# DeltaNet turns: weight splits in two pieces at later parts, and the identity added by VectorE

**Profile.** The page is one execution under the profiler, slowest core; times in us unless marked ns, Lnnn a source line. Parts: engine busy times, 40 slices in busy tenths (PEclk is TensorE's granted clock), DMA queues, the critical chain, the costliest instruction groups (busy, mean ns, idle before and its releaser), DMA issues. The chain is left out here.

```text
span 3105.6 us, 50344 instructions
## 1 busy us (share of the span) xinstructions
PE 2652.8 (85%) x15405; PEld 2517.3 (81%) x15405; DVE 1875.3 (60%) x3581; ACT 1169.4 (38%) x1975; POOL 750.8 (24%) x1341
## 2 busy tenths in 40 slices
PE   2469999999998888988898898897898888888697
PEld 2458999999897878877787788896887788787697
DVE  3888888888744455565556556335556565555533
ACT  1033333333324334434443443323443443444322
POOL 3212222222111033133323322103323322331211
PEclk9999999999998899999999999998999999999699
DMA  9546666666532311111111111332111111111042
GB/s 240 192 181 240 228 235 232 228 229 232 206 135 81 136 65 62 68 61 61 61 68 62 67 61 64 133 124 106 61 67 61 61 65 66 61 64 54 4 156 94
DMA packets 115614, 362.82 MB, mean 117 GB/s; under 512 B 29072, under 2 KB 31248, under 8 KB 114640
## 3 DMA queue, kind: packets, MB, share of 16 engines
q1 hardware_dynamic: 69408, 252.74, 23.1%
q0 software_dynamic: 21280, 87.44, 8.1%
q10 hardware_dynamic: 24848, 21.82, 2.7%
HBM read 346.22 MB, written 15.73 MB: 117 GB/s over the span
## 5 line engine op out<-in xcount | busy, mean ns | idle before, releaser
L438 PE MATMUL bank<-h_hi,w_hi 128*128 128x384 f32 x2576 | 1000.0, 388 | 47.9 <-DVE h_lo L1110 33.2
L406 DVE TENSOR_TENSOR w_lo<-raw,w_hi 128x1024 fp32r<-128x1024 f32 x418 | 529.7, 1269 | 632.4 <-ACT w_hi L398 591.8
L440 PE MATMUL bank<-h_hi,w_lo 128*128 128x384 f32 x2576 | 885.5, 344 | 0.0
L439 PE MATMUL bank<-h_lo,w_hi 128*128 128x384 f32 x2576 | 883.9, 343 | 0.0
L398 ACT ACTIVATE w_hi<-raw 128x1024 fp32r<-128x1024 f32 x418 | 440.3, 1056 | 482.3 <-PE bank L440 450.1
L438 PEld LDWEIGHTS bank<-h_hi,w_hi 128*128 128x128 f32 x2576 | 502.4, 195 | 71.2 <-issue 45.5
L439 PEld LDWEIGHTS bank<-h_lo,w_hi 128*128 128x128 f32 x2576 | 503.8, 196 | 13.5 <-issue 7.2
L440 PEld LDWEIGHTS bank<-h_hi,w_lo 128*128 128x128 f32 x2576 | 499.1, 194 | 0.0
L1075 DVE SCALAR_TENSOR_TENSOR ada_terms<-raw_ada,cond_rows 128x1024 f32<-128x1024 f32 x256 | 312.7, 1222 | 13.9 <-DMA raw_ada<-in_late 9.5
L438 PE MATMUL bank<-y_hi,w_hi 128*128 128x384 f32 x768 | 264.4, 344 | 32.6 <-DVE y_lo L1180 22.3
L1516 POOL CAST inv_x<-inv_x 128x128 fp32r<-128x128 f32 x576 | 181.7, 349 | 378.1 <-DVE inv_x L1344 360.9
(11 more groups left out here) (201 smaller groups left out, 3886.4 us busy)
## 6 DMA issues: line engine op xcount, KB each, us to landing
raw<-in_stream SPq DMA_DIRECT2D x482, 512.0 KB, 3.3
raw_ada<-in_late POOLq DMA_DIRECT2D x128, 512.0 KB, 3.6
x_kept<-y POOLq DMA_DIRECT2D x2, 3072.0 KB, 9.8
y<-x_kept POOLq DMA_DIRECT2D x2, 3072.0 KB, 10.9
bias<-in_rpb ACTq DMA_DIRECT2D x16, 256.0 KB, 7.2
S<-in_state ACTq DMA_DIRECT2D x16, 256.0 KB, 2.6
out_state_out<-s_out ACTq DMA_DIRECT2D x16, 256.0 KB, 2.0
y<-in_x ACTq DMA_DIRECT2D x1, 3072.0 KB, 18.7
```

Of the source, the lines that this page charges most:

```text
L406: nc.vector.tensor_tensor(w_lo[:, mk % SPLIT_SLOTS, :], raw[:, raw_n % RAW_SLOTS, :], w_hi[:, mk % SPLIT_SLOTS, :].bitcast(F32), ALU.subtr ...
L438: nc.tensor.matmul(bank[:, 0:T], w_hi[:, slot, w], hi[:, kt, :], start=kt == 0, stop=False)
L439: nc.tensor.matmul(bank[:, 0:T], w_hi[:, slot, w], lo[:, kt, :], start=False, stop=False)
L440: last = nc.tensor.matmul(bank[:, 0:T], w_lo[:, slot, w], hi[:, kt, :], start=False, stop=kt == KT - 1)
```

**Timings so far.**

| what | value |
|---|---|
| median of 3 runs (lowest to highest) | 3107.52 us (3105.05 to 3108.42) |
| the profiled execution: its time, its span | 3107.15 us, 3105.6 us |
| mean granted TensorE clock | 0.948 |
| busy: PE, DVE, ACT, POOL | 2652.8, 1875.3, 1169.4, 750.8 us |
| w_hi splits (L398), busy, mean of one | 418, 440.3 us, 1056 ns |
| w_lo splits (L406), busy, mean of one | 418, 529.7 us, 1269 ns |
| VectorE idle before w_lo, most of it for w_hi | 632.4 us, 591.8 us |
| TensorE idle before the transposes at L777, for POOL inv_x | 106.1 us |
| TensorE idle before the off products at L786, for DVE inv_cross | 88.6 us |

**Computes.**

```python
def deltanet_mix(h, w_in, conv_w, ...):
    proj = h @ w_in
    qkv = jax.nn.silu(short_conv(proj[..., :DN_CONV_WIDTH], conv_w))
    ...
def chunk_gated_delta(q, k, v, g, beta, s0):
    ...
    a_mat = (jnp.where(strict, jnp.einsum('bhnid,bhnjd->bhnij', kb, k) * decay, 0.0)
             + jnp.eye(DN_CHUNK, dtype=jnp.float32))
    rhs = jnp.concatenate([v * beta[..., None], kb * jnp.exp(gc)[..., None]], axis=-1)
    sol = lax.linalg.triangular_solve(a_mat, rhs, left_side=True, lower=True, unit_diagonal=True)
    ...
```

**Modification.** In DeltaNet turns each split is made in two pieces of 512 columns: w_hi at parts 1 and 2 of a half, w_lo at parts 3 and 5, where both were whole at part 0. The count in `hi_ready` goes up by two for a half. In the other phases the splits stay whole and where they were. The identity is added to `inv_c` by VectorE, behind `both` and ahead of `masked`, and GpSimd starts with the first operand.

```diff
--- before.py
+++ after.py
@@ -182,6 +182,7 @@
 
 
 TAPS_AT = 4 * FILL
+HI_AT, LO_AT = (1, 2), (3, 5)
 DN_PARTS = [("part", k, f) for k in range(12) for f in range(FILL)]
 DN_CHAIN = [item for _, item in _chain]
 DN_PLAN = merge(_chain, DN_PARTS)
@@ -388,24 +389,30 @@
             raw_n = n + ahead * per + kk
             return raw_n, m + k
 
-        def split_hi(act, phase, turn, k):
+        def piece_of(piece):
+            return slice(0, HALF) if piece is None else slice(piece * HALF // 2, (piece + 1) * HALF // 2)
+
+        def split_hi(act, phase, turn, k, piece=None):
 
             raw_n, mk = split_place(phase, turn, k)
             _, _, per, split, _, _ = pos[phase]
             act.wait_ge(raw_full[raw_n % RAW_SLOTS], 16 * (raw_n // RAW_SLOTS + 1) + turn * (16 * per // RAW_SLOTS))
             if mk >= SPLIT_SLOTS:
                 act.wait_ge(s["halves_done"], mk - SPLIT_SLOTS + 1 + turn * split)
-            nc.scalar.activation(w_hi[:, mk % SPLIT_SLOTS, :], raw[:, raw_n % RAW_SLOTS, :], ACT.Copy)\
-                .then_inc(s["hi_ready"], 1)
-
-        def split_lo(dve, phase, turn, k):
+            w = piece_of(piece)
+            nc.scalar.activation(w_hi[:, mk % SPLIT_SLOTS, w], raw[:, raw_n % RAW_SLOTS, w], ACT.Copy)\
+                .then_inc(s["hi_ready"], 2 if piece is None else 1)
+
+        def split_lo(dve, phase, turn, k, piece=None):
 
             raw_n, mk = split_place(phase, turn, k)
             split = pos[phase][3]
-            dve.wait_ge(s["hi_ready"], mk + 1 + turn * split)
-            nc.vector.tensor_tensor(w_lo[:, mk % SPLIT_SLOTS, :], raw[:, raw_n % RAW_SLOTS, :],
-                                    w_hi[:, mk % SPLIT_SLOTS, :].bitcast(F32), ALU.subtract)\
-                .then_inc(consumed[raw_n % RAW_SLOTS], 1)
+            w = piece_of(piece)
+            dve.wait_ge(s["hi_ready"], 2 * mk + (1 if piece == 0 else 2) + turn * (2 * split))
+            i = nc.vector.tensor_tensor(w_lo[:, mk % SPLIT_SLOTS, w], raw[:, raw_n % RAW_SLOTS, w],
+                                        w_hi[:, mk % SPLIT_SLOTS, w].bitcast(F32), ALU.subtract)
+            if piece != 0:
+                i.then_inc(consumed[raw_n % RAW_SLOTS], 1)
 
         def operands_ready(pe, phase, k, part):
 
@@ -791,7 +798,7 @@
                     for u in range(4):
                         mm = nc.tensor.transpose(bank[:, u * P:(u + 1) * P], g["x1"][:, u, :].bitcast(F32), K["ident"])
                 elif name == "res":
-                    wait_steps(pe, turn, ring_free(f"{name}_{c}"), ("act", f"turned_{c}"), ("pool", f"plus_one{c}"))
+                    wait_steps(pe, turn, ring_free(f"{name}_{c}"), ("act", f"turned_{c}"), ("dve", f"plus_one{c}"))
                     for u in range(4):
                         mm = nc.tensor.matmul(bank[:, u * P:(u + 1) * P], g["c"][:, u, :], g["turned"][:, u, :],
                                               start=True, stop=True)
@@ -954,8 +961,9 @@
 
                 for item in DN_PLANS[phase]:
                     what, arg = item[0], item[1] if len(item) > 1 else None
+                    if what == "part" and item[2] in HI_AT:
+                        split_hi(act, phase, turn, arg + LOOKAHEAD, HI_AT.index(item[2]))
                     if what == "part" and item[2] == 0:
-                        split_hi(act, phase, turn, arg + LOOKAHEAD)
                         if arg in (2, 4, 6, 8):
                             j = arg // 2 - 1
                             bank = tile_done(act, phase, turn, j)
@@ -1239,8 +1247,8 @@
 
                 for item in DN_PLANS[phase]:
                     what, arg = item[0], item[1] if len(item) > 1 else None
-                    if what == "part" and item[2] == 0:
-                        split_lo(dve, phase, turn, arg + LOOKAHEAD)
+                    if what == "part" and item[2] in LO_AT:
+                        split_lo(dve, phase, turn, arg + LOOKAHEAD, LO_AT.index(item[2]))
                     elif what == "squares" and next_head is not None:
 
                         wait_steps(dve, turn, ("pool", "g_mask2", True))
@@ -1295,6 +1303,9 @@
                         wait_steps(dve, turn, ("dve", f"c{c}"), ("pool", "y1", True))
                         done("dve", f"both{c}", nc.vector.tensor_tensor(
                             inv["both", c][:], inv["c", c][:, 0:2, :], inv["c", c][:, 2:4, :], ALU.add))
+                        wait_steps(dve, turn, ("dve", f"both{c}"))
+                        done("dve", f"plus_one{c}", nc.vector.tensor_tensor(
+                            inv["c", c][:], inv["c", c][:], K["ident"].unsqueeze(1).broadcast_to([P, 4, P]), ALU.add))
                         both = decay[c][:].rearrange("p (d v) i -> p d v i", d=2)
                         done("dve", f"masked{c}", nc.vector.tensor_tensor(
                             both, both, gram[:, 1, :, :].unsqueeze(2).broadcast_to([P, 2, 2, P]), ALU.mult))
@@ -1486,14 +1497,12 @@
                         square_qk(pool, turn, ("pe", "applyB"))
                         mask_steps(pool, turn, ("pe", "applyB"))
                     elif what == "gram":
-                        ident = K["ident"].unsqueeze(1).broadcast_to([P, 4, P])
                         first = consts[:, CONSTS.index("first"):CONSTS.index("first") + 2, :]\
                             .rearrange("p v (b t i) -> p (v b) t i", t=2, i=2)
 
 
-                        wait_steps(pool, turn, ("dve", f"both{arg}"), ("pool", "y1", True))
-                        done("pool", f"plus_one{arg}", nc.gpsimd.tensor_tensor(inv["c", arg][:], inv["c", arg][:], ident, ALU.add))
-                        wait_steps(pool, turn, ("pool", f"plus_one{arg}"))
+                        wait_steps(pool, turn, ("dve", f"plus_one{arg}"), ("pool", "y1", True))
+                        lone()
                         for right in range(2):
                             side = inv["x1", arg][:, 2 * right:2 * right + 2, :].rearrange("p v (b t i) -> p (v b) t i", t=2, i=2)
                             i = nc.gpsimd.tensor_tensor(side, starting(inv["c", arg], right), first, ALU.mult)
```

**Outcome.** Faster: a run takes 4.8% less time than it did.

The kernel after takes 2956.95 us as the median of 4 runs (2951.04 to 2961.48), the kernel before 3106.61 us (3105.05 to 3108.42). The ratio is 0.9517, 95% interval 0.9498 to 0.9536: 149.7 us faster.

What follows compares the result with a forecast made beforehand. TensorE was taken to bound the DeltaNet turns, standing still where inversion steps were late. Gains of 65 (split), 40 (identity) and 27 (clock) less 30 (new waits), about 102 us, gave 3005 us, range 2950 to 3065.

Steps and rivals of the forecast that it cites:

- the first wait: TensorE's wait for VectorE's inv_cross in the DeltaNet turns: 88.6 us over the whole run, at most 1.3 us each.
- Nothing holds a step up: With split pieces at parts 1, 2 and 3, 5, no inversion step is held more than about 0.7 us; 65 us gained.
- ScalarE's w_hi itself waits for the weight slot: At a half's first part, w_hi waits for the weight slot while VectorE's w_lo stands 2.10 us for w_hi.
- the pieces help: Splits made in pieces at parts 1, 2 and 3, 5 hold no step up by more than about 0.7 us.
- w_lo waits no more: In pieces at later parts of a half, VectorE's w_lo should no longer wait for w_hi, 2.10 us before.
- The identity's move, 40 us: Identity from GpSimd (1.64 us) to VectorE (0.69 us): chunk 2's operand about 2.6 us sooner a turn, over 15 filled turns.
- The clock, 27 us: A TensorE gap near 2 us may spare the granted clock's fall: 3.7 us a turn, 55 in all, half counted.
- The 30 us set against it, for new waits: Loss of 30 us where split pieces and VectorE's extra work fall on other steps.
- the way to the other side (3125 us): VectorE late: 3 x 0.69 us lie fully on each of 16 gram chains, pieces merely move cross waits; slower 0.05.

**Why the prediction was right on the direction and the first wait, and short by 48 us.**

The forecast was 3005 us, in a range of 2950 to 3065; 2956.95 us was measured, 149.7 us faster than before where 102 had been counted. The main cause is VectorE's place in line. At each half's first part its w_lo stood for a w_hi that ScalarE had not made yet (2.10 us at the border that was looked at), and the inversion and normalization steps queued behind it, so TensorE waited 88.6 us for inv_cross (the result of the cross step) and 19.6 us for dn_qk (the normalized q and k). With w_lo alone moved to part 3, whole, and the identity on VectorE, the kernel took 2955.9 us, and both waits were gone. They were gone too, at 2977.3 us, with the whole w_lo left at the first part but made one half later, when its w_hi was there: so it was the standing that cost, not the 1.23 us of the operation.

- **"Nothing holds a step up" after the move of the split: right, and sized too small.** The forecast took three quarters of the 88.6 us, 65 us. All of it went, and 19.6 us for dn_qk that had not been counted, 108.2 us together. With the splits alone changed the kernel took 2977.3 us, 127 us faster.
- **That ScalarE's w_hi itself waits for the weight slot: at few borders.** At the border that was looked at TensorE had ended the half that frees the slot at 1457.35 us, and ScalarE began w_hi at 1457.88, behind the copy of an inversion transpose in its own order. Over two turns it stood idle for the slot before 4 of 24 w_hi, 14.7 us in all. That VectorE stood for w_hi holds all the same.
- **That the pieces help: not so.** The forecast gave as a reason that a piece holds a step up by 0.7 us at most. With both splits whole, at parts 1 and 3, the kernel took 2952.4 us, no slower than with pieces; with pieces at part 0 it took 3073.9 us. Pieces are not free: two of ScalarE take 2 x 634 ns where a whole one takes 1059 ns, two of VectorE 2 x 748 ns for 1225 ns, both off the path.
- **That w_lo waits no more: right for most.** VectorE's idle time for w_hi fell from 591.8 to 254.1 us; 174.8 us of that is before the whole splits of the other phases, which were not changed.
- **The identity's move, 40 us: this term missed.** The forecast put the identity step at 0.69 us on VectorE for 1.64 on GpSimd, which was right (692 ns for 1616 ns in the mean), and had the first operand of the third chunk (chunk 2, counted from 0) ready 2.6 us sooner in each of 15 turns, all of it saved. TensorE's wait ahead of level 1 fell by 13.6 us only, from 106.1 to 92.5; the move alone made the kernel 21 us faster, 10.2 us of it in that wait. One turn before, and one after (gram: VectorE's first step of a chunk; L1499 and L1508: GpSimd's operand; L777 and L784: TensorE's transposes that read it):

```profile
1424.10 0.49 PE L692 MATMUL bank<-dn_qk 128*128 128x128 f32 x2 [1.51 <-DVE dn_qk L1276]
...
1428.28 0.69 DVE L1283 TENSOR_TENSOR gram<-bank,consts 128x512 f32<-128x512 f32 x1
...
1433.65 2.31 POOL L1499 TENSOR_TENSOR inv_x<-inv_c,consts 128x256 fp32r<-128x256 f32 x2
...
1434.58 0.68 DVE L1283 TENSOR_TENSOR gram<-bank,consts 128x512 f32<-128x512 f32 x1
...
1439.16 1.44 POOL L1499 TENSOR_TENSOR inv_x<-inv_c,consts 128x256 fp32r<-128x256 f32 x2
...
1440.65 0.69 PE L777 MATMUL bank<-consts,inv_x 128*128 128x128 f32 x2 [2.28 <-POOL inv_x L1499]
```

```profile
1393.64 0.39 PE L699 MATMUL bank<-dn_qk 128*128 128x128 f32 x2
...
1398.33 1.25 DVE L412 TENSOR_TENSOR w_lo<-raw,w_hi 128x512 fp32r<-128x512 f32 x1
1399.49 0.68 DVE L1291 TENSOR_TENSOR gram<-bank,consts 128x512 f32<-128x512 f32 x1
...
1402.89 1.70 POOL L1508 TENSOR_TENSOR inv_x<-inv_c,consts 128x256 fp32r<-128x256 f32 x2 [2.71 <-DVE inv_c L1307]
...
1403.32 0.69 DVE L1291 TENSOR_TENSOR gram<-bank,consts 128x512 f32<-128x512 f32 x1
...
1404.64 0.69 PE L784 MATMUL bank<-consts,inv_x 128*128 128x128 f32 x2 [2.55 <-POOL inv_x L1508]
...
1407.00 2.06 POOL L1508 TENSOR_TENSOR inv_x<-inv_c,consts 128x256 fp32r<-128x256 f32 x2 [2.41 <-DVE inv_c L1307]
...
1409.12 0.69 PE L784 MATMUL bank<-consts,inv_x 128*128 128x128 f32 x2 [1.87 <-POOL inv_x L1508]
```

  Counted in us from the turn's dn_qk transposes on TensorE (1424.10 before, 1393.64 after), these rows give:

  | | second chunk, before and after | third chunk, before and after |
  |---|---|---|
  | VectorE begins gram | 4.18, 5.85 | 10.48, 9.68 |
  | GpSimd's operand is ready | 11.86, 10.95 | 16.50, 15.42 |
  | TensorE comes to it | 8.43, 8.45 | 14.27, 13.61 |
  | TensorE waits | 3.49, 2.55 | 2.28, 1.87 |

  The third chunk's operand came 1.1 us sooner, not 2.6. The w_lo of 2.29 us is gone from ahead of its gram step, but two of VectorE's identity steps (2 x 0.69 us) and a piece of w_lo (1.25 us) have come there. And of the 1.1 us TensorE's wait fell by 0.4 only, for it comes 0.7 us sooner itself, having waited less for the second chunk. The forecast had left out the piece, and had reckoned as if TensorE's arrival stayed.
- **The clock, 27 us: the condition was wrong, the sign right.** It was argued that a gap near 2 us might spare the fall to the lower level. The longest gaps of the turn looked at were 2.55 and 1.87 us and the granted clock fell all the same, in every turn; it was low for 10.2 us a turn before, and for 10.2 and 6.8 us in turn after. Summed in steps of 1 us over two turns, each step weighted by how far its granted clock lay below 1.00, TensorE was busy 7.10 us a turn at the lower level before and 6.06 after. At half speed that is a gain of about 0.5 us a turn, 8 us in all (an estimate, half of the difference times 15). With the identity alone moved the clock was low for 6.8 us a turn beside a gap of 3.91 us, so the longest gap does not decide it.
- **The busy time outside the clock was not in the forecast.** Of the 27.6 us by which TensorE's busy time fell, about 20 are left when the clock's 8 are taken off; and with the splits alone changed it fell by 20.2 us although the clock was low as long as before. A matmul that follows a wait is shown longer: 0.44 us a pair at L786 behind 1.31 us of waiting, where a pair without a wait takes 0.33; that line's busy time fell from 108.3 to 100.5 us as its 75 waits went. The matmul ahead of a wait counts longer too: its record of 0.34 us is otherwise overlapped by the next, which starts 0.18 us on. For the 75 + 13 waits that went, 0.11 + 0.16 us each would make 24 us (an estimate from these rows), near the 20 that were found.
- **The 30 us set against it, for new waits: too many.** One appeared, 11.8 us for k_nat, and it is within the 92.5 us above.

The misses cancel in part: 43 us more in the waits for inv_cross and dn_qk, 26 less in the wait ahead of level 1, 19 less from the clock, 20 of busy time that was not counted and 30 that was set against it for nothing make 48 us. That the time still fell inside the range, 7 us from its end, owes something to this luck.

That VectorE would become the late engine, the way to the other side (3125 us), holds for one stretch alone, the gram steps, where its identity steps and a piece of w_lo ate a good part of what the identity's move should have brought. Elsewhere it had idle time enough for its added 33.2 us: it is busy 64% of the span, and TensorE waits for inv_cross no more.

**What to carry to other kernels.**

In an engine that works in order, what an instruction waits for is charged to all that stand behind it; so put work with slack (here made three halves ahead) where its inputs are long ready, after the urgent steps and not before them, and look for it in the idle time of an engine that is nowhere near busy. Try the place before the size: moving one whole operation three parts back did all that two kinds of pieces did. And when a chain's supplier is made faster, follow the whole order of the engine that takes the work over, and reckon from when the consumer will arrive, not from when it did: of 2.6 us that were forecast for an operand, 1.1 came, and 0.4 of them were saved.

**What the runs showed of the hardware.**

**VectorE and GpSimd hold each other up.** In before, w_lo took 2.29 us where 1.23 is usual, when it met GpSimd's identity step (1431.93 to 1433.57 us):

```profile
1432.37 2.29 DVE L406 TENSOR_TENSOR w_lo<-raw,w_hi 128x1024 fp32r<-128x1024 f32 x1
```

It ended 1.09 us after the GpSimd step did, about its own length. The other way round, with w_lo whole at part 0 and its w_hi ready, two GpSimd copies took 1.67 us where 0.53 is usual:

```profile
1427.90 1.67 POOL L1527 CAST inv_x<-inv_x 128x128 fp32r<-128x128 f32 x2 [0.25 <-DVE inv_x L1357]
...
1428.11 1.31 DVE L412 TENSOR_TENSOR w_lo<-raw,w_hi 128x1024 fp32r<-128x1024 f32 x1
```

The Trainium skill's page "SBUF — State Buffer", section "Who interferes with whom", says that the port pair that VectorE shares with GpSimd is an exclusive lock, and that a VectorE instruction with two inputs in SBUF contends with a GpSimd instruction that reads SBUF, since its second input comes through the shared read interface. Both cases agree with it: w_lo ended about its own length behind GpSimd's step, and the GpSimd copies ended at 1429.57, just behind w_lo at 1429.42. VectorE's inv_c operations fell from 464 to 364 ns in the mean when the identity left GpSimd, with nothing else changed, and the GpSimd copies went the other way, from 349 to 402 ns, in the kernel after. None of this had been priced.

**VectorE and ScalarE kept to their order.** At the border that was looked at, the cross product's record on TensorE ended at 1458.26 us; VectorE stood at a w_lo that itself only waited until 1458.97, and took the product up at 1460.64. ScalarE began w_hi, whose slot was free at 1457.35, only behind the copy ahead of it, at 1457.88. The Trainium skill's page "PSUM — Partial Sum Buffer", section "Engine vs sequencer instructions", calls the queues of ScalarE, VectorE and GpSimd strict FIFO. The trace agrees, by these times.
